# Transposing gathered expert tokens on VectorE, in 32x32 squares, for all blocks but the first of each layer

**Trace summary.** One profiled execution on the slowest core, in us unless ns is written; L12 is line 12 of the kernel. 1 busy time (PEld: TensorE's weight loads), 2 busy tenths in 40 slices (PEclk: granted clock), 3 DMA queues, 4 the chain that ended last, 5 costly groups with the idle time before them and its releaser, 6 DMA issues. The chain is left out here.

```text
span 2331.9 us, 27146 instructions
## 1 busy us (share of the span) xinstructions
PE 2155.5 (92%) x11018; PEld 1390.8 (60%) x11018; DVE 879.8 (38%) x1522; ACT 532.8 (23%) x1002; POOL 214.2 (9%) x238
## 2 busy tenths in 40 slices
PE   6999999999999999899699999999999999969990
PEld 3447744576467644788444676446746775458880
DVE  1125410254444364431252453005434444753216
ACT  2014401242134300122130331113402440012212
POOL 1000010020100000110110002002101000011102
PEclk9999999999999999899899999999999999979995
DMA  8241052311110334799852211411111105049984
GB/s 326 95 168 37 19 203 90 118 51 40 41 70 19 130 138 194 289 361 359 304 195 116 95 37 59 162 77 66 44 58 57 37 19 225 38 167 360 361 319 162
DMA packets 56398, 332.71 MB, mean 143 GB/s; under 512 B 6720, under 2 KB 7168, under 8 KB 27152
## 3 DMA queue, kind: packets, MB, share of 16 engines
q1 hardware_dynamic: 33408, 238.70, 27.1%
q0 software_dynamic: 13920, 56.68, 6.5%
q10 hardware_dynamic: 8944, 35.57, 3.9%
HBM read 300.19 MB, written 34.93 MB: 144 GB/s over the span
## 5 line engine op out<-in xcount | busy, mean ns | idle before, releaser
L737 PE MATMUL ps<-ring,hT 128*128 128x512 f32 (+1 forms) x1280 | 535.7, 573 | 10.3 <-DMA ring<-in_wall 4.7
L737 PE MATMUL ps<-hT,ring 128*128 128x320 f32 x1536 | 464.5, 440 | 1.6 <-ACT R L1188 1.6
L737 PEld LDWEIGHTS ps<-ring,hT 128*128 128x128 f32 x1280 | 240.6, 192 | 271.0 <-issue 252.1
L737 PEld LDWEIGHTS ps<-hT,ring 128*128 128x128 f32 x1536 | 272.8, 190 | 100.7 <-ACT R L1188 3.4
L737 PEld LDWEIGHTS ps<-zT,ring 128*128 128x128 f32 x2176 | 254.7, 195 | 18.4 <-issue 15.3
L737 PE MATMUL ps<-zT,ring 128*128 128x128 f32 x2176 | 259.2, 279 | 2.3 <-ACT zT L1403 2.3
L737 PE MATMUL ps<-R,ring 128*128 128x512 f32 (+1 forms) x768 | 211.1, 435 | 4.6 <-DVE zT L1691 3.2
L1350 ACT COPY R<-ps 128x512 f32<-128x512 f32 (+2 forms) x170 | 99.5, 585 | 387.7 <-PE ps L941 385.3
L737 PEld LDWEIGHTS ps<-R,ring 128*128 128x128 f32 x768 | 116.9, 191 | 98.6 <-issue 92.5
L737 PE MATMUL ps<-ring,zT 128*128 128x512 f32 x320 | 140.9, 600 | 3.7 <-DVE zT L1691 3.7
L878 PE MATMUL ps<-R 64*128 64x128 f32 (+3 forms) x992 | 126.6, 381 | 7.0 <-ACT R L1255 3.4
(11 more groups left out here) (229 smaller groups left out, 1956.6 us busy)
## 6 DMA issues: line engine op xcount, KB each, us to landing
ring<-in_wall SPq DMA_DIRECT2D x224, 1024.0 KB, 8.1
y_rows<-R ACTq DMA_DIRECT2D x34, 512.0 KB, 9.2
R<-in_rows POOLq DMA_DIRECT2D x2, 4096.0 KB, 14.8
R<-mrows POOLq DMA_DIRECT2D x16, 512.0 KB, 17.5
R<-in_x ACTq DMA_DIRECT2D x10, 512.0 KB, 9.8
h_rows<-R ACTq DMA_DIRECT2D x10, 512.0 KB, 2.6
R<-in_bias POOLq DMA_DIRECT2D x8, 384.0 KB, 4.1
x_state<-R POOLq DMA_DIRECT2D x1, 2560.0 KB, 9.8
```

The costliest lines, as they stand in the source:

```text
L737: ins = nc.tensor.matmul(out, w, m, start=start, stop=stop, **kw)
```

**Starting point.**

| | us |
|---|---|
| median of three runs | 2328.99 |
| the profiled execution | 2334.08 |
| its span in the trace | 2331.9 |
| busy: TensorE / VectorE / ScalarE / GpSimd | 2155.5 / 879.8 / 532.8 / 214.2 |

**Computes.**

```python
for e in range(N_EXPERTS):                       # 16 experts, D_MODEL 1024, D_EXPERT 256
    he = silu(xt @ w1[e]) * (xt @ w3[e])
    out = out + comb[:, e:e + 1] * (he @ w2[e])  # comb is zero where e isn't one of a token's two
```

**Modification.** The transposes of block 0 stay on TensorE and ScalarE. Those of blocks 1 to 16 of each layer are done by VectorE: sixteen instructions a block, each turning eight 32x32 squares (32 partitions x 256 elements) from `xg` straight into `xgT`. They stand in VectorE's queue ahead of the work on `he` of the block before. Each waits for the one before it. The gather of block e into a used slot now waits for VectorE.

```diff
                     for e in range(NB):                      # GpSimd
                         pool.wait_ge(v_idx, e + 1)
-                        if e >= 3:
-                            pool.wait_ge(pe_xg, e - 2)
+                        if e == 3:
+                            pool.wait_ge(pe_xg, 1)
+                        if e > 3:
+                            pool.wait_ge(v_xg, 16 * (e - 3))
                         gather(e, e % 3)
...
                     for e in range(NB):                      # TensorE
-                        pe.wait_ge(a_xg, e + 1)
+                        if e == 0:
+                            pe.wait_ge(a_xg, 1)
+                        else:
+                            pe.wait_ge(v_xg, 16 * e)
                         if e >= 2:
                             pe.wait_ge(v_he, e - 1)
                         hidden(e, 0, take("w1", int(e > 0)))
-                        if e + 1 < NB:
-                            transpose_tokens(e + 1)
...
                     keep_tokens(0)                           # ScalarE
                     for e in range(NB):
-                        if e + 1 < NB:
-                            keep_tokens(e + 1)
                         if e:
                             keep_output(e - 1)
...
+                    def transpose_blocks(e):                 # VectorE
+                        dve.wait_ge(xg_in[e % 3], 16 * (e // 3 + 1))
+                        if e >= 2:
+                            dve.wait_ge(pe_h, e - 1)
+                        rows4 = xg[:, e % 3, :].rearrange("p (k j c) -> p k j c", k=KB, j=4)
+                        for i in range(4):
+                            for j in range(4):
+                                ch.step(V_.transpose(xgT[32 * j:32 * j + 32, e % 2, :, 32 * i:32 * i + 32], rows4[32 * i:32 * i + 32, :, j, :]), v_xg)
+
                     for e in range(NB):
+                        if e + 1 < NB:
+                            transpose_blocks(e + 1)
                         dve.wait_ge(a_esg, e + 1)
```

More of the change, by code:

```diff
@@ L315, in build_kernel @@
         v_rank = sem("ranks_kept")
+        v_xg = sem("tokens_transposed_by_dve")
         v_pt = sem("third_chunk_kept")
@@ L1117, in transpose_tokens @@
                         pe.wait_ge(xg_in[e % 3], 16 * (e // 3 + 1))
-                        if e:
-                            pe.wait_ge(a_xg, e)
                         for k in range(KB):
@@ L1399, in keep_tokens @@
                         act.wait_ge(pe_xg, e + 1)
-                        if e >= 2:
-                            act.wait_ge(pe_h, e - 1)
                         ch.step(nc.scalar.copy(xgT[:, e % 2].rearrange("p k t -> p (k t)"), flat(2, 1024)), a_xg)
```

**Effect.**

| | before | after |
|---|---|---|
| median of five runs, us | 2328.99 (2326.7 to 2334.41) | 2344.48 (2341.92 to 2345.88) |
| span of the profiled execution, us | 2331.9 | 2342.3 |
| busy TensorE / VectorE / ScalarE, us | 2155.5 / 879.8 / 532.8 | 2132.0 / 1102.9 / 500.9 |

What follows compares the result with a forecast made beforehand. TensorE was taken to bound the expert blocks at 11.66 us each; +7.5 at the start, 5 x +0.7 and about 10 x -0.75 gave +3.5 us a layer, +7 in both: 2336 us, range 2313 to 2395.

Steps and rivals of the forecast that it cites:

- The term for the start: Ahead of block 1, VectorE is busy until 953.75 us, so TensorE stands still about 7 us; summed as +7.5 us a layer.
- A transpose's price: Each VectorE transpose step takes about 0.46 us (425 ns plus a gap of some 35 ns), 7.3 us a block.
- 32-bit squares go at half rate: Slower case: a square takes about 0.7 us, VectorE bounds every block at about 14 us, total some 2440 us.
- The blocks behind the normalisation: Blocks 3 to 7 cost VectorE about 12.1 us, over the old 11.66, so TensorE waits; summed as 5 x +0.7 us.
- The saving in the other blocks: About 10 other blocks a layer at -0.75 us each, not the full 0.87, as DMA engines are at nine tenths.

**Why the prediction was right, and where it was short.**

The prediction forecast a kernel slower by 7 us, 2336 us in a range of 2313 to 2395, and gave a slower kernel a chance of one half; measured were 2344.48 us against 2328.99, slower by 15.5 us. The direction and the mechanism held. The term for the start was too small, and the slower clock behind it was missing.

**The main cause: the squares of block 1 stand in VectorE's queue behind its ranks (the steps that work out where each token goes) and, in layer 0, its modulation columns.** The prediction said that TensorE would stand still for about 7 us once a layer; its sum put the start at +7.5 us, without saying where the other half microsecond comes from. TensorE waited 8.7 us in layer 0 and 9.5 us in layer 1, and block 1 began 8.79 and 7.89 us later after block 0 than before. The wait in layer 0 is the 7.50 us of the squares and 1.07 us more, as TensorE was done with block 0 at 953.71 us and VectorE with its ranks and columns at 954.78; before the change VectorE was done 0.3 us before TensorE began block 1. That this is the main cause is shown from both sides: with block 1 alone given back to TensorE the kernel took 2326.57 us, 0.23% faster than before, and with block 1 alone on VectorE it took 2353.65 us, 0.89% slower.

**The step that was missing: the clock after the standstill.** The term for the start counted the wait and nothing behind it. TensorE's granted clock was 0.65 in the mean over the first 6 us after the wait, and the first half of block 1 took 5.67 us in layer 0 and 6.37 us in layer 1 instead of 3.82, so +1.85 and +2.55 us. With block 1 on TensorE the same half took 3.82 us again. The kernel before had shown the price already: the first half of its block 0, which also begins behind waits, took 5.67 us at a clock of 0.68. The Trainium skill (TensorE: Matmul & The Clock Gate, part 1) describes an array that drops to 1.2 GHz when TensorE has been idle; the trace agrees.

**A transpose's price held.** The prediction took 0.46 us a step from the nearest form, 7.3 us a block; measured are 436 ns and 7.50 us a block, or 0.469 us a step. That 32-bit squares go at half rate did not come about (the prediction put that case at 0.7 us, though twice the 425 ns of the nearest form is 0.85). The Trainium skill (Vector Engine (DVE) Microarchitecture Reference, section 3.8) says that the reorder array sustains one element per cycle and lane; the trace agrees so far as a transpose of 256 elements per partition takes 436 ns here beside 425 ns for an ordinary operation of as many per partition.

**The blocks behind the normalisation came out as forecast, in part by luck: +0.7 us each in the sum, +0.66 measured** (12.32 instead of 11.66 us). The working gave 12.1 us for such a block, which is only +0.4; the sum took +0.7 without a reason. The prediction called them blocks 3 to 7, after the blocks whose `he` (the hidden values of an expert) VectorE makes there; TensorE's waits of 1.37 us stand ahead of blocks 5 to 9, whose squares come right behind that work. Against the block spacing of 10.79 us that TensorE alone needs they cost 1.53 us each. With blocks 4 to 9 given back to TensorE the ratio to the kernel before went from 1.006 to 1.0027.

**The saving in the other blocks was nearly right, for a wrong reason.** Ten blocks at -0.75 us were forecast, 7.5 us a layer, less than the full 0.87 because of the busy DMA engines. The DMA engines took nothing: undisturbed blocks came every 10.79 us, the full 0.87 less, and in the kernel with blocks 1 and 4 to 9 on TensorE the transfers held 379 GB/s without TensorE waiting for weights. But two of those blocks have further work on VectorE ahead of their squares (a scaling of rows ahead of block 4, the ranks of the extra block for overflow ahead of block 14), with waits of 0.78 and 0.63 us. So nine of the ten blocks saved 6.13 us in layer 0, and with the 0.87 us of block 1, which the slower clock hides, the ten saved 7.0 us.

Put together for layer 0: +8.79 at the start, +0.98 in block 1 (the clock's 1.85 less the saved 0.87), +3.28 behind the normalisation, -6.13 in the rest, so +6.92 us, where the prediction had +3.5. Of the difference, 1.3 us are the wait and 1.85 us the clock; the other two terms were off by 0.5 us or less. Layer 1 has +6.72.

What stays open: the two stages explain 13.6 of the 15.5 us between the medians, and the traced executions are only 10.4 us apart, so that outside of these stages the traced one after the change was 3.2 us shorter. No run shows where these differences come from; the five runs before the change spread over 7.7 us.

**What to carry to other kernels.**

Before work goes from a busy engine to an idle one, look at what stands ahead of it in the new engine's queue at that very moment: VectorE was 38% busy over the span, but in the 23 us ahead of the squares of block 1 in layer 0 for 19.1 us, and the rest was short gaps between chained steps. Here the worst place set the price, so move the work only in those blocks where the new engine has the slack: with nine of the seventeen blocks on VectorE the kernel took 2319.57 us, with sixteen 2344.48. And count the slower clock behind a standstill of TensorE as part of that standstill.

**What the runs showed of the hardware.**

A transpose of eight 32x32 squares of 32-bit floats takes VectorE 436 ns, so a 128x128 square costs it 0.94 us (7.50 us for eight), while TensorE's queue is held 0.11 us by one (0.87 us for eight). The Trainium skill (VectorE: DVE Perf Modes, The three transpose paths) gives the two as 390 ns on TensorE and 311 ns on VectorE, for 16-bit elements and with VectorE turning 32x32 blocks only. That is another case than this one: here the elements have 32 bits, each VectorE instruction works on 32 partitions, and TensorE's transposes stand in a stream. The measured costs differ by a factor of more than eight, the other way round, and for this kernel the measurement decides.

The gather's issue on GpSimd took 0.93 us beside the transposes and 1.86 us beside the normalisation steps of VectorE (two tile inputs of 1024 elements each per partition); so the transposes didn't hold it up.
